# Three of eight down products placed between the input projection and the out-projection of a decoder trunk, one of them ahead of the convolution

### What is the reference?

```python
h = rms_norm(x, g_mix_pre) * (1 + sc1) + sh1
u_pool, h_b, bg, cg, a_c, b_c = jnp.split(h @ w_in, list(o), axis=-1)
y_a, new_pool = pool_mixer(u_pool, past_pool, pos0, pool_w, pool_scale)
conv_b, new_sconv = causal_dwconv(cg * h_b, past_sconv, sconv_w)       # width 3
y_b = bg * conv_b
glu = a_c * jax.nn.sigmoid(b_c)
conv_c, new_cconv = causal_dwconv(glu, past_cconv, cconv_w)            # width 31
y_c = jax.nn.silu(layer_norm(conv_c + cconv_b, cln_g, cln_b))
mix = jnp.concatenate([y_a, y_b, y_c], axis=-1) @ w_out
x = x + gt1 * rms_norm(mix, g_mix_post)

h = rms_norm(x, g_ffn_pre) * (1 + sc2) + sh2
up_c, new_ffn = causal_dwconv(h @ w_up, past_ffn, ffn_conv_w)          # width 3
gate, val = jnp.split(up_c, 2, axis=-1)
ff = (jax.nn.silu(gate) * val) @ w_down
x = x + gt2 * rms_norm(ff, g_ffn_post)
```

### What was edited?

The down products before the out-projection become three. In beats whose mixer has no decode rows the first of the three stands ahead of the convolution; ScalarE evicts its result behind the convolution's. The sums of the layer norm stand in the second of the three. The turn keeps five down products, with the sums of squares at other places in them and other places for ScalarE's squares and evictions. The squares get six buffers in place of four.

```diff
-NUPB, NACC, NSQ = 3, 4, 4
+NUPB, NACC, NSQ = 3, 4, 6
...
-            plan_down(F, range(2))
+            plan_down(F, range(3))
...
-            plan_down(F, range(2, 5))
+            plan_down(F, range(3, 5))
...
-        squares_of(post1, range(2))
+        squares_of(post1, range(3))
+        sq_order.extend([None] if post1 else [])
         squares_of(post0, range(KC))
-        squares_of(pre1, range(4))
-        squares_of(post1, range(2, 4))
-        squares_of(pre1, range(4, KC))
-        squares_of(post1, range(4, KC))
+        squares_of(pre1, range(2))
+        squares_of(post1, range(3, 5))
+        squares_of(pre1, range(2, KC))
+        squares_of(post1, range(5, KC))
+        sq_order.extend([None] if post1 else [])
...
                 if F and mo == 0:
-                    stat((*F, "post1"), 1)
+                    stat((*F, "post1"), 2)
...
+            early = F and not (M and "s" in segs_of(M[1]))
             if F:
                 pe.wait_ge(dve_done, ("a", *F, NPAIR - 1))
-                row("wd", 1, F, 0, NPAIR, AA, lambda k: layer_sums(M) if M and k == 18 else None)
+            if early:
+                row("wd", 1, F, 0, NPAIR, AA)
+            if M:
+                mix_conv(M)
+            if F and not early:
+                row("wd", 1, F, 0, NPAIR, AA)
+            if F:
+                row("wd", 1, F, 1, NPAIR, AA, lambda k: layer_sums(M) if M and k == 18 else None)
+                stat(post1, 0)
+                row("wd", 1, F, 2, NPAIR, AA)
+                stat(post1, 1)
             elif M:
                 layer_sums(M)
-            if F:
-                row("wd", 1, F, 1, NPAIR, AA)
-                stat(post1, 0)
...
                 def last_sums(k):
-                    if k == 12:
+                    if k == 10:
                         stat(post0, KC - 1)
 
-                def first_half(k):
-                    if k == 11:
-                        for c in range(4):
-                            stat(pre1, c)
-
-                def second_half(k):
-                    if k == 8:
-                        stat(post1, 2)
+                def sums_01(k):
+                    if k == 16:
+                        stat(pre1, 0)
+                        stat(pre1, 1)
+
+                def sums_25(k):
+                    if k == 5:
+                        stat(pre1, 2)
+                        stat(pre1, 3)
+                    if k == 17:
                         stat(post1, 3)
-                        for c in range(4, KC):
-                            stat(pre1, c)
-
-                row("wd", 1, F, 2, NPAIR, AA, last_sums)
+                        stat(post1, 4)
+                        stat(pre1, 4)
+                        stat(pre1, 5)
+
+                def sums_67(k):
+                    if k == 6:
+                        stat(pre1, 6)
+                        stat(pre1, 7)
+
+                row("wd", 1, F, 3, NPAIR, AA, last_sums)
                 stat_s(post0)
-                row("wd", 1, F, 3, NPAIR, AA)
-                row("wd", 1, F, 4, NPAIR, AA, first_half)
+                row("wd", 1, F, 4, NPAIR, AA, sums_01)
                 for b in ada("down", t, 1):
                     mod_block(*b)
-                row("wd", 1, F, 5, NPAIR, AA, second_half)
+                row("wd", 1, F, 5, NPAIR, AA, sums_25)
+                row("wd", 1, F, 6, NPAIR, AA, sums_67)
                 stat_s(pre1)
-                row("wd", 1, F, 6, NPAIR, AA)
-                stat(post1, 4)
                 row("wd", 1, F, 7, NPAIR, AA)
                 stat(post1, 5)
...
                     run(VQ[:, c, o:o + n], VB[:, c, o:o + n], AF.Square).then_inc(act_done.inc(("vq", l, q, c, seg)), 1)
+            if F and "s" not in segs:
+
+                row(F, 1, 0, FF)
             for ch in range(2):
...
-            if F:
+            if F and not (M and "s" not in segs_of(M[1])):
                 row(F, 1, 0, FF)
             if M:
                 warm(AF.Ln)
...
             if F:
                 row(F, 1, 1, FF)
+                row(F, 1, 2, FF)
...
                 root((*M, "post0"))
                 square_two((*M, "pre1"), 0)
+            if F:
+                row(F, 1, 3, FF)
+            if M:
                 square_two((*M, "pre1"), 2)
             if F:
-                row(F, 1, 2, FF)
-                row(F, 1, 3, FF)
+                row(F, 1, 4, FF)
             if M:
                 square_two((*M, "pre1"), 4)
                 square_two((*M, "pre1"), 6)
                 if "s" in segs_of(M[1]):
                     square_samples((*M, "pre1"), X[1])
-                if F:
-                    root((*M, "pre1"))
             if F:
-                row(F, 1, 4, FF)
                 row(F, 1, 5, FF)
             if M:
-                if not F:
-                    root((*M, "pre1"))
+                root((*M, "pre1"))
                 operand(M, 1, range(KC))
```

More of the change, by code:

```diff
@@ L141, in program @@
     ooc_d = dout("o_old_cconv", [DEPTH, 128, 3 * 16 * (HC + 4)])
-    nwords = 53100
+    nwords = 53208
     arena = nc.alloc_sbuf_tensor("arena", [128, nwords], F32)
@@ L532, in mix_in, with mix_conv @@
                 mod_block(*b)
+        def mix_conv(M):
+            l, q = M
+            segs = segs_of(q)
             for c in range(3):
@@ L632, in beside @@
             elif F:
-                for mo in range(2, KC):
+                for mo in range(3, KC):
                     row("wd", 1, F, mo, NPAIR, AA)
```

### What does the profiler show before the change?

One profiled execution on the slowest core, in us unless ns is written; L12 is line 12 of the kernel. 1 busy time (PEld: TensorE's weight loads), 2 busy tenths in 40 slices (PEclk: granted clock), 3 DMA queues, 4 the chain that ended last, 5 costly groups with the idle time before them and its releaser, 6 DMA issues.

```text
span 3669.0 us, 58113 instructions; the slowest of 8 cores (3646.5 to 3669.0 us)
## 1 busy us (share of the span) xinstructions
PE 3040.4 (83%) x18451; PEld 1399.1 (38%) x18776; DVE 2271.4 (62%) x3829; ACT 2210.2 (60%) x4879; POOL 622.4 (17%) x1158
## 2 busy tenths in 40 slices
PE   4586887988888898989897798987889778897896
PEld 2233433434334343433343344433434334343343
DVE  2373572756729476675847478493874838648393
ACT  2473653746547475666666376664856649566483
POOL 1120211212112121212121021210212112021120
PEclk9798998999999999999998899998999999999898
DMA  9997997979989798969978588786878868798684
GB/s 169 159 168 131 163 166 138 163 136 165 170 139 163 137 165 146 159 117 177 157 125 170 101 132 154 124 136 114 132 131 138 136 115 126 122 142 136 113 144 98
DMA packets 225737, 520.72 MB, mean 142 GB/s; under 512 B 28960, under 2 KB 70560, under 8 KB 225312
## 3 DMA queue, kind: packets, MB, share of 16 engines
q0 software_dynamic: 166944, 447.91, 76.7%
q1 hardware_dynamic: 58496, 69.08, 7.2%
HBM read 943.58 MB, written 25.48 MB: 264 GB/s over the span
## 4 chain that ended last, share of the span: by engine, by line
PE 38%; DMA 21%; DVE 15%; ACT 13%; issue 11%; SPq 2%; DVEq 0%; ACTq 0%; POOL 0%; POOLq 0%
PE psum L436 33%; ACT arena L658 11%; DVE arena L1332 7%; DMA gated_rows<-arena 6%; DMA arena<-w_down 4%; DMA arena<-gated_rows 4%; DVE arena L1340 3%; DMA arena<-w_ada 2%; PE psum L444 2%; PE psum L547 2%; ACT L658 2%; DMA arena<-w_in_ga 2%; DMA arena<-w_up 2%; DVE arena L1016 2%; DMA arena<-xp 1%
## 5 line engine op out<-in xcount | busy, mean ns | idle before, releaser
L436 PE MATMUL psum<-arena 128*128 128x512 bf16 (+1 forms) x14385 | 2790.7, 349 | 358.4 <-ACT arena L658 195.9
L436 PEld LDWEIGHTS psum<-arena 128*128 128x128 bf16 x14680 | 1252.7, 100 | 1849.9 <-issue 582.5
L1332 DVE SCALAR_TENSOR_TENSOR arena<-arena 128x512 f32<-128x512 bf16 x1760 | 1081.7, 654 | 227.0 <-ACT arena L658 156.9
L658 ACT ACTIVATE arena<-psum 128x512 bf16<-128x512 f32 (+5 forms) x1792 | 832.0, 539 | 528.4 <-PE psum L436 356.2
L658 ACT ACTIVATE arena<-arena 128x512 f32<-128x512 f32 (+8 forms) x1753 | 838.9, 557 | 445.9 <-DVE arena L1332 170.1
L658 ACT ACTIVATE arena<-psum,arena 128x512 f32<-128x512 f32 (+2 forms) x1236 | 812.0, 690 | 458.0 <-PE psum L436 240.3
L1463 POOL DMA_DIRECT2D arena<-w_up x704 | 379.2, 540 | 1178.0 <-PE psum L436 895.0
L1016 DVE TENSOR_TENSOR arena<-arena 128x1024 f32<-128x1024 f32 x128 | 156.1, 1220 | 451.2 <-ACT arena L658 451.2
L1340 DVE TENSOR_TENSOR arena<-arena 128x512 bf16<-128x512 f32 (+1 forms) x352 | 245.4, 701 | 27.2 <-ACT arena L658 27.2
L984 DVE TENSOR_TENSOR arena<-arena 128x1024 f32<-128x1024 f32 x128 | 154.9, 1222 | 142.2 <-ACT arena L658 142.2
L547 PE MATMUL psum<-arena 128*32 128x512 bf16 (+1 forms) x1920 | 123.8, 420 | 121.8 <-DMA arena<-gated_rows 90.4
(11 more groups left out here) (69 smaller groups left out, 536.5 us busy)
## 6 DMA issues: line engine op xcount, KB each, us to landing
arena<-w_up POOLq DMA_DIRECT2D x704, 256.0 KB, 6.9
arena<-w_down POOLq DMA_DIRECT2D x128, 704.0 KB, 13.5
arena<-w_ada POOLq DMA_DIRECT2D x64, 768.0 KB, 14.4
arena<-w_out POOLq DMA_DIRECT2D x128, 256.0 KB, 5.0
arena<-gated_rows SPq DMA_DIRECT2D x144, 135.0 KB, 9.7
arena<-cconv_cw POOLq DMA_DIRECT2D x16, 768.0 KB, 10.1
arena<-w_in_gb POOLq DMA_DIRECT2D x16, 768.0 KB, 8.8
arena<-w_in_ga POOLq DMA_DIRECT2D x16, 768.0 KB, 10.4
```

Of the source, the lines that this page charges most:

```text
L436: ins = nc.tensor.matmul(out[:, 0:ncols(seg)], lhsT=lhs(k), rhs=rhs(k), start=(k == 0), stop=(k == nk - 1))
L658: return nc.scalar.activation(out=out, in_=in_, func=func, **kw)
L1332: v.scalar_tensor_tensor(out=dst, in0=U[:, gv, kk:kk + NPC] if seg == "p" else Us[:, gv, :, kk:kk + 4], scalar=wk, in1=dst, op0=ALU.mult, ...
```

### What were the times without the change?

| | before |
|---|---|
| time, median of 3 runs | 3667.8 us (3665.2 to 3862.69) |
| profiled execution: its time / its span | 3670.05 us / 3669.0 us |
| PE busy | 3040.4 us (83%) |
| DVE busy | 2271.4 us (62%) |
| ACT busy | 2210.2 us (60%) |
| DMA queue q0 (weights) | 447.91 MB, 76.7% of 16 engines' span |
| chain that ended last | PE 38%, DMA 21%, DVE 15%, ACT 13%, issue 11% |

### What was expected?

TensorE was taken as the engine everything waits for in the 15 beats. 5.2 - 1.2 - 0.8 = 3.2 us in 11 beats, 35 us, plus about 1 us in four others: 39 us, 3629 us; predicted 3630, range 3600 to 3668.

### Faster or slower?

Change in run time: +2.5%.

The kernel became slower: 3772.3 us (median of 4 runs, 3736.7 to 3926.4) against 3670.6 us (median of 4); the ratio is 1.025, with a 95% interval of 1.0126 to 1.0374, so that the loss is clear and whether it exceeds 2 per cent is not. The profiled execution took 3753.4 us, its span 3752.3 us. Executions disturbed by a lower clock on one die are left out of ratios, but one of 3791.3 us, with one die at a granted clock of 0.90, is still in this one, and without it the ratio is 1.02.

A forecast was written before the change was run, and what follows sets the result against it.

The forecast's parts named there:

- the wait before the out-projection: TensorE's 3.16 us wait between layer norm and out-projection, of which some 1.5 us was to stay.
- in the four decode beats 1 us each: Beats with decode rows keep the product behind the convolution; about 1 us gained in each.
- the out-projection's own evictions (1.2 us): Two evictions instead of one stand between the swish and the out-projection's evictions: 1.2 us lost per beat.
- six PSUM banks for all beats: The ring of banks for TensorE's results was taken to have six, with no beats excepted.
- the held bank: Next product takes the early product's bank, emptied after the last convolution group, some 2.5 us late; layer norm starts 2 us later.
- 2 us back: Layer norm no longer waits for the eviction before its table load, which makes up its 2 us later start.
- The convolution's end: With a down product put ahead, the convolution was to end about when it did: 5.2 us gained in 11 beats.
- the longest wait for the rows, 16.4 us: One convolution wait for gated_rows, of 90.4 us in all, taken to be in the first beat.
- The hole: Third convolution group's 3.46 us wait plus about 1.7 us of slow matmuls, to be filled by a product of about 5 us.
- The turn: It loses one product, about 5 us of filling; operands come about 2 us forward, so the shorter filling just fits.
- a ScalarE that starts 0.8 us behind: ScalarE some 0.8 us behind at the up-projection's start, subtracted from the gain in each of 11 beats.
- the case named for a slower kernel: The 2.5 us bank wait lowers the clock and the turn overruns: 2 us lost per beat, 30 us, 3698 us.

### Why was the prediction wrong?

Forecast were 3630 us and a gain of 39 us; measured was a loss of 2.5 per cent (1.7 when the kernel was timed again), 83 us between the two profiled spans (3669.0 and 3752.3 us). Totals by stage below are of core 1, whose matmul records are complete.

**The main cause.** Between convolution and out-projection TensorE waits for the eviction of the second down product, and in ScalarE's program this eviction stands behind the layer norm's root, the swish and a table load of 1.28 us. In 8 of the 11 beats whose mixer has no decode rows the sum of the product's squares, now placed ahead of the out-projection, waits 3.6 us for it (28.7 us); in the 3 others, where unit F has decode rows, the decode part of the third product waits 3.0 us for its bank (9 us); in the 4 beats whose mixer has decode rows the third product waits 10.3 us for its bank (41.3 us). The matmuls behind these pauses are slow. With that one eviction moved ahead of the root in all beats the kernel took 0.997 of the time of the kernel before; with it moved in the decode beats alone 1.011, in the others alone 1.008, and with it left in place 1.025 and, timed again, 1.017. With no product ahead of the convolution but the eviction left in place the kernel still took 1.017.

**Where the prediction failed: the wait before the out-projection.** It said that of this wait of 3.16 us some 1.5 us would stay, and that in the four decode beats 1 us each would be gained. It counted the evictions behind the swish only against the out-projection's own evictions (1.2 us). It did not see that the change puts the sum of the second product's squares in front of the out-projection. That is a step of TensorE that waits for the second eviction, so the wait reaches past the swish: in one such beat the swish ends at 1680.4 us and the sum starts at 1683.2 us. And it took six PSUM banks for all beats. From the first decode beat on, one of them has been given to the sums of the decode rows; with five, and four layer norm sums that take a bank each, the third product takes the second's bank and runs behind the hole that it was to fill.

The numbers add up. The prediction left the time from the input projection's end to the out-projection's start unchanged in 11 beats and let it grow by 4 us in each of the four others, 16 us; it grew by 134 us. Moving the eviction took back 38.6 us in the decode beats and 31.1 us in the others, 70 of the 118 us that were not forecast. Some 27 us more lie ahead of the convolution's end. The last 23 us are what remains in the 11 beats with the eviction moved, 190.2 against 166.8 us, or 2.1 us a beat.

**Those 2.1 us: the held bank and the clock behind it.** The prediction saw that the product behind the convolution takes the early product's bank and finds it some 2.5 us late (the trace: 1.8 to 2.2 us in eight beats, 2.7 us ahead of the pooling matmuls in three). It let the layer norm win 2 us back, since its table load no longer stands behind an eviction. This offset was right in its mechanism: with the eviction moved, the path from the layer norm's sums to the end of the swish was 1.5 us a beat shorter than before (77.5 against 94.1 us in 11 beats). What the sum left out is the slow matmuls. With the early product the next one started 2.4 us a beat later, and up to the end of the layer norm's sums it took 77.5 us in 11 beats where it had taken 64.3 us, 1.2 us a beat more. In the two runs without an early product the same stretch took 63.4 us, 5.76 us in every beat, so the slow matmuls come with the held bank.

**The convolution's end.** It was to stay where it was with one product already done, 5.2 us gained per beat. The wait for the rows fell (90.4 to 64.3 us on the slowest core, 101.5 to 63.7 us on core 1), but by less than the 54 us that eleven early products take (11 x 4.91 us), and the convolution ended later: 26.7 us in all, and 30.2 us, or 2.7 us a beat, in the 11 beats with an early product. In three beats, where two or three blocks of conditioning weights stand between the input projection's and the down product's, the early product waited for its own weights, 7.24 us in one of them on the slowest core and 15.6 us in the three on core 1. This lengthening does not depend on the core or on the early product. Over the 11 beats the stretch took 165 to 189 us before and 205 to 228 us after on the six cores with complete records (195 to 223 us when the change was timed again), and 213 to 227 us in the kernel with no early product and the eviction moved; there the rows were waited for 130 us, against 101.5 us before the change. It offsets much of what the shorter turn gives, and with the eviction moved the kernel is no faster than before. That fits a third w_down block of 704 KB being loaded beside the rows where a w_out block of 256 KB was, but no run isolates this.

The prediction also took the longest wait for the rows, 16.4 us, for that of the first beat, which has no down product. It stands in the third:

```profile
580.47 3.60 PE L547 MATMUL psum<-arena 128*32 128x512 bf16 x32 [16.42 <-DMA arena<-gated_rows]
```

The hole was not one of 5.2 us in each of 11 beats: on core 1 the convolution's groups waited 11 to 16 us in five of them and 3 to 6 us in the six others.

**The clock.** By the cores' mean granted clock (0.944 and 0.931 on the slowest) an estimate of the time at the lower level, 1.2 GHz, is 2 x (1 - 0.944) x 3669.0 = 411 us before and 2 x (1 - 0.931) x 3752.3 = 518 us after. At most half of the 107 us between them can be lost to slower matmuls, and part of it is pauses. It is a follower: with the eviction moved in the decode beats, the clock over such a stretch went from 0.90 to 1.00 and the third product from 6.96 to 4.91 us. The Trainium skill, "TensorE: Matmul & The Clock Gate", part 1, has the array at one of two levels according to how busy it has lately been. The trace agrees for the longer pauses: the out-projection's first 8 matmuls took 3.46 us behind the 3.59 us wait and 1.89 us without it. Behind the bank wait of 2.19 us the matmuls ran at full speed in one beat and not in another.

**What held.** The turn, with a product less and six buffers for squares, became 5.2 us shorter in each of the 15 beats (78.1 us); its operands came in time, as forecast. The up-projection grew by 12.8 us, where a ScalarE that starts 0.8 us behind was to cost 9 us in 11 beats. Of the case named for a slower kernel, a clock that falls over the bank wait and a turn that overruns, the first half came, at 13 us in the 11 beats, and the second did not.

### What carries over to other kernels?

When work of one engine is moved forward to fill a hole, look up in each other engine's program where the instruction stands that frees its buffer or feeds its next step; if that stands behind the very chain that makes the hole, the filling waits for the end of the hole. Count the buffers of a ring in the stage where they are used, since a ring may have fewer later in the program. The Trainium skill, "Perfetto Trace Analysis", section Matmuls, lets groups rotate through PSUM banks so that the evictions of one overlap the matmuls of the next. Here the 10.33 us wait shows what is left of that when the eviction is queued behind other work. An eviction whose result TensorE needs soon belongs ahead of a long chain on the evicting engine when it hardly delays that chain: here it made the path from the layer norm's sums to the end of the swish 0.3 us longer in a beat without decode rows and took a wait of 3.6 us away.

### What was not expected of the hardware?

A sum of a single matmul, 0.38 us long and needed by nobody for tens of microseconds, held back the 64 matmuls of the out-projection by 2.7 us: in these traces TensorE's matmuls start in program order, also past one that waits for something that the next do not need.

A pause of 3.46 us ahead of a convolution group and one of 3.59 us ahead of the out-projection were each followed by matmuls at half speed (32 in 3.54 us, not 1.91 us; 8 in 3.46 us, not 1.89 us), while 2.11 us ahead of the same convolution group, after the change, left it at full speed. So did 3.20 us ahead of such a group in the kernel before (core 1, 32 in 1.91 us), so the length of the pause alone does not tell.

The table loads of ScalarE took 1.28 us each, and the next instruction began 0.02 us later. The Trainium skill, "ScalarE: Activation LUTs", section "What ACT_TABLE_LOAD costs", states the same 1283 ns and adds a drain of about 1380 ns to each switch of tables; ahead of the load at 1680.45 the activation before it had ended at 1680.44, so no such drain is seen here, and the measurement decides.
